# Adding the token rows on TensorE in the last scatter, and a new order of fill work in the second layer

**Profiler page.** How to read it: one execution, slowest core, us unless ns; L and a number is a source line. 1 busy time by engine, 2 the same in 40 slices (tenths; PEclk the granted TensorE clock), 3 DMA queues, 4 the chain that set the end, 5 groups by cost and what they waited for, 6 DMA issues and landing times.

```text
span 1241.1 us, 13752 instructions
## 1 busy us (share of the span) xinstructions
PE 1164.1 (94%) x5533; PEld 515.1 (42%) x5533; DVE 279.8 (23%) x673; ACT 187.7 (15%) x441; POOL 56.4 (5%) x68
## 2 busy tenths in 40 slices
PE   4999999999988899899999999999999998989898
PEld 1445464443423233334344454753434434343333
DVE  1146533121010101021232354312021110202013
ACT  1224322010000000001021343210001100000010
POOL 0412000000000000000013020000000000000000
PEclk9999999999999999999999999999999999999999
DMA  9999999999999999999997559899999999999997
GB/s 375 383 383 375 414 423 429 424 431 427 429 427 427 429 429 428 429 427 429 420 392 259 203 196 397 339 391 413 426 428 428 428 428 428 428 430 428 427 425 296
DMA packets 60084, 494.18 MB, mean 398 GB/s; under 512 B 5490, under 2 KB 6658, under 8 KB 28420
## 3 DMA queue, kind: packets, MB, share of 16 engines
q1 hardware_dynamic: 56992, 485.88, 94.5%
q0 software_dynamic: 2864, 7.46, 1.9%
q10 hardware_dynamic: 180, 0.17, 0.0%
HBM read 490.72 MB, written 3.16 MB: 398 GB/s over the span
## 4 chain that ended last, share of the span: by engine, by line
PE 72%; DMA 24%; issue 2%; ACT 1%; SPq 1%; DVE 1%; POOL 0%; DVEq 0%
PE bank L1190 39%; PE bank L942 12%; DMA ring<-in_w_up 9%; DMA ring<-in_w_gate 7%; DMA ring<-in_w_down 6%; PE bank L952 3%; PE bank L1140 3%; PE bank L898 3%; PE bank L1151 3%; DMA ring<-in_w_in_ab 2%; PE bank L874 2%; PE bank L1216 1%; PE bank L959 1%; PE bank L997 1%; PE bank L1246 1%
## 5 line engine op out<-in xcount | busy, mean ns | idle before, releaser
L1190 PE MATMUL bank<-ring,hT 128*64 128x512 f32 x2520 | 574.3, 606 | 48.0 <-issue 20.1
L1190 PEld LDWEIGHTS bank<-ring,hT 128*64 128x64 f32 x2520 | 191.2, 139 | 401.6 <-issue 392.8
L942 PE MATMUL bank<-ring,hT 128*128 128x512 f32 x320 | 141.8, 600 | 3.1 <-DMA ring<-in_w_in_ab 2.4
L942 PEld LDWEIGHTS bank<-ring,hT 128*128 128x128 f32 x320 | 60.5, 192 | 79.9 <-issue 77.3
L1983 DVE TENSOR_TENSOR work<-work,bank 128x512 f32<-128x512 f32 x56 | 38.5, 688 | 164.0 <-PE bank L1151 163.8
L1976 DVE TENSOR_TENSOR work<-work,bank 128x512 f32<-128x512 f32 x32 | 22.0, 688 | 223.6 <-PE bank L1190 198.8
L1190 PE MATMUL bank<-work,hT 128*64 128x512 f32 x284 | 69.5, 593 | 0.0
L1140 PE MATMUL bank<-work 128*128 128x128 f32 x512 | 60.3, 275 | 0.0
L1140 PEld LDWEIGHTS bank<-work 128*128 128x128 f32 x512 | 58.7, 192 | 1.6 <-issue 1.6
L1519 ACT ACTIVATE hT<-bank 128x512 f32<-128x512 f32 x32 | 19.0, 595 | 256.9 <-PE bank L1246 256.9
L2024 DVE COPY work<-bank 128x512 f32<-128x512 f32 x14 | 9.7, 692 | 207.3 <-PE bank L1190 207.3
(11 more groups left out here) (220 smaller groups left out, 754.4 us busy)
## 6 DMA issues: line engine op xcount, KB each, us to landing
ring<-in_w_gate SPq DMA_DIRECT2D x56, 2048.0 KB, 17.7
ring<-in_w_up SPq DMA_DIRECT2D x50, 2048.0 KB, 17.2
ring<-in_w_down SPq DMA_DIRECT2D x46, 2048.0 KB, 17.0
ring<-in_w_mod SPq DMA_DIRECT2D x23, 2048.0 KB, 11.1
work<-in_w_up SPq DMA_DIRECT2D x8, 2048.0 KB, 15.2
ring<-in_w_down SPq DMA_DIRECT2D x14, 1024.0 KB, 14.7
ring<-in_w_in_c SPq DMA_DIRECT2D x6, 2048.0 KB, 21.1
ring<-in_w_in_ab SPq DMA_DIRECT2D x4, 2048.0 KB, 21.6
```

The costliest lines, as they stand in the source:

```text
L942: ins = pe.matmul(b[:, 0:n], hT[:, c, t * P:(t + 1) * P], w[:, c, 0:n], start=i == 0, stop=i == DC - 1)
L1190: ins = pe.matmul(bank[banks[j]][64 * e:64 * e + 64, :], lhs[:, 4 * h + c, 64 * e:64 * e + 64], weights(e, c, j), start=(h, c) == (0, 0), ...
```

**Timings so far.**

| what | value |
|---|---|
| median of 3 runs | 1244.72 us (1243.37 to 1246.33) |
| the profiled execution, its span | 1242.9 us, 1241.1 us |
| TensorE busy | 1164.1 us (94%) |
| VectorE, ScalarE busy | 279.8 us (23%), 187.7 us (15%) |
| read from and written to memory | 490.72 MB, 3.16 MB |
| DMA share, 200 to 560 us | 1.01 |
| DMA share in 660:680, 680:700, 700:720, 720:740 us | 0.67, 0.69, 0.27, 0.62 |
| DMA share in 740:760, 760:780 us | 1.01, 1.01 |
| DMA share in 796:800, 800:804, 804:808, 812:816 us | 0.92, 0.17, 0.80, 0.64 |
| DMA share from 816 us to 1220 us | 0.98 to 1.02 |

**Reference program.**

```python
for l in range(DEPTH):
    hp, hs = _adaln(xp, norm_mix[l], sh_p, sc_p), _adaln(xs, norm_mix[l], sh_s, sc_s)
    ...  # input projection, attention (with cached keys for xs), output projection
    xp = xp + g_p * op
    xs = xs + g_s * os_
    xp = xp + gf_p * _moe(_adaln(xp, norm_ffn[l], shf_p, scf_p), ...)
    xs = xs + gf_s * _moe(_adaln(xs, norm_ffn[l], shf_s, scf_s), ...)

def _moe(h, ...):          # scores, top 2 of the best group, then for all experts
    hid = silu(h @ w_gate[e]) * (h @ w_up[e]) * gates[e]
    return sum over e of hid @ w_down[e]
```

**Patch.** For the last pair, TensorE first writes `x` into the scatter's four banks by products with the identity (`rows_first`), between the halves of the last down projection, and the scatter then accumulates onto them. In the first layer `shift_logits(1)` moves from between the scatters to just ahead of `rows_first`. The additions `add_last` become copies (`rows_out`); in the first layer ScalarE squares the sample's rows straight from the banks, and in the second layer ScalarE makes the copies. In the second layer the modulation unit (1, 2, 0) moves from turn 1 to turn 0, input unit 4 for t = 0 is done before it, and unit 5 for t = 1 after it; `values` waits only for the input unit that it reads. The transposes of the sample's rows (`hk`, 1) are split into halves and move behind the last output projection. The first product takes the chunks of its left side in another order there, and `keep_busy` is issued less.

```diff
@@ FILL[1]
-        "scores": [("in", 4, 1), ("in", 5, 1)],
-        0: [("in", 4, 0)],
-        1: [("T", 0), ("mod", 1, 2, 0), ("in", 5, 0)],
+        "scores": [("in", 4, 1), ("in", 4, 0)],
+        0: [("mod", 1, 2, 0), ("in", 5, 1)],
+        1: [("T", 0), ("in", 5, 0)],
...
-        7: [("hT", 1, 1), ("wo", 0, 0), ("hk", 1), ("woh", 0), ("woh", 1), ("rt", 1), ("xT",),
-            ("rt", 0), ("hT", 1, 0), ("hk", 0), ("pos",)]}}
+        7: [("hT", 1, 1), ("wo", 0, 0), ("woh", 0), ("woh", 1), ("rt", 1), ("xT",), ("hkh", 1, 0),
+            ("rt", 0), ("hT", 1, 0), ("hkh", 1, 1), ("hk", 0), ("pos",)]}}
@@ TensorE
                 if (l, kind, t) == (1, 1, 0):
-                    keep_busy(5)
+                    keep_busy(2)
...
-                    c = 4 * ((i + 1) % 2) + i // 2
+                    half = (i + 1 + l) % 2
+                    c = 4 * half + i // 2
...
-                if j % BATCHES == 0:
-                    pe.wait_ge(*emptied_by(("qkv", l, IN_UNITS[l] - 1, t)))
+                if l == 0 and j % BATCHES == 0:
+                    pe.wait_ge(*emptied_by(("qkv", 0, 4, t)))
+                elif l == 1 and b % 2 == 0:
+                    pe.wait_ge(*emptied_by(("qkv", 1, 4 + b // 2, t)))
...
-                if l == 1:
-                    pe.wait_ge(mod_emptied, 6)
-                    keep_busy(2)
...
+                def rows_first(n):
+
+                    pe.wait_ge(m["y_added"], 4 * n + 5)
+                    for t in (1, 0):
+                        for h in range(2):
+                            pe.matmul(last_bank(t, h)[:, :], K("ident"), x[:, t, h * UC:(h + 1) * UC], start=True, stop=False)
+
                 def last_scatter():
...
                             pe.matmul(last_bank(t, h)[:, :], GT[:, t, :], ydg[t][:, h * UC:(h + 1) * UC],
-                                      start=True, stop=True).then_inc(m["scattered"], 1)
-                        if (l, t) == (0, 1):
-                            shift_logits(1)
+                                      start=False, stop=True).then_inc(m["scattered"], 1)
...
                         pe.wait_ge(m["ht_ready"], 2 * n + 2)
+                        if l == 0:
+                            shift_logits(1)
+                        rows_first(n)
                         last_product(n, 10, (6, 7), hidT, m["down_half"])
@@ ScalarE
+                end = more * PAIRS + PAIRS
+                if l == 0:
+                    for u in range(2):
+                        act.wait_ge(m["scattered"], 4 * end + u + 1)
+                        act.activation(xn(0, 1)[:, u * UC:(u + 1) * UC], last_bank(1, u)[:, :], ACT.Square,
+                                       accum_out=ss[:, 1 + 4 * u:2 + 4 * u]).then_inc(half_squares if u == 0 else ssq_ready, 1)
+                else:
+                    for t in (1, 0):
+                        for u in range(2):
+                            act.wait_ge(m["scattered"], 4 * end + 2 * (1 - t) + u + 1)
+                            act.activation(x[:, t, u * UC:(u + 1) * UC], last_bank(t, u)[:, :], ACT.Copy).then_inc(x_ready, 1)
@@ VectorE
-                def add_last(n, t, u):
+                def rows_out(n, t, u):
...
-                    dve.tensor_tensor(x[:, t, cols], x[:, t, cols], last_bank(t, u)[:, :], ALU.add).then_inc(x_ready, 1)
+                    dve.tensor_copy(x[:, t, cols], last_bank(t, u)[:, :]).then_inc(x_ready, 1)
...
                 if l == 0:
-                    add_last(end, 1, 0)
-                    add_last(end, 1, 1)
                     gate_down(0, 0)
-                    norm_asked(1, 0, 1)
                     gate_down(0, 1)
+                    first_half_scaled(1, 0, 1)
+                    rows_out(end, 1, 0)
+                    second_half_asked(1, 0, 1)
+                    rows_out(end, 1, 1)
+                    dve.wait_ge(x_ready, 4 + 2)
                     normed_rows(1, 0, 1)
-                    add_last(end, 0, 0)
+                    rows_out(end, 0, 0)
                     modulate(1, 0, 1)
-                    add_last(end, 0, 1)
+                    rows_out(end, 0, 1)
...
                 else:
                     gate_down(0, 0)
                     gate_down(0, 1)
-                    for t in (1, 0):
-                        for u in range(2):
-                            add_last(end, t, u)
```

More of the change, by code:

```diff
@@ L157, in banks_of @@
         return [("hk", l, rest[0], h) for h in range(2)]
+    if kind == "hkh":
+        return [("hk", l) + rest]
     if kind == "rt":
@@ L936, in project @@
                 for i in range(DC):
-                    c = 4 * ((i + 1) % 2) + i // 2
+                    half = (i + 1 + l) % 2
+                    c = 4 * half + i // 2
                     if first and i < 6:
-                        pe.wait_ge(chunk_ready[("dve", "act")[i % 2]], 3 * l + i // 2 + 1)
+                        pe.wait_ge(chunk_ready[("act", "dve")[half]], 3 * l + i // 2 + 1)
                     elif first:
-                        pe.wait_ge(*emptied_by(("hT", l, 0, t, (i + 1) % 2)))
+                        pe.wait_ge(*emptied_by(("hT", l, 0, t, half)))
                     ins = pe.matmul(b[:, 0:n], hT[:, c, t * P:(t + 1) * P], w[:, c, 0:n], start=i == 0, stop=i == DC - 1)
@@ L1060, in logits, with token_rows @@
                     keep_busy(2)
-            def token_rows(l, t):
-                for h in range(2):
+            def token_rows(l, t, halves=(0, 1)):
+                for h in halves:
                     if (l, t, h) == (1, 0, 1):
@@ L1107, in meanwhile @@
                         {"rc": shift_logits, "xT": rows_transposed}[item[0]](l)
+                    elif item[0] == "hkh":
+                        token_rows(l, item[1], item[2:])
                     else:
@@ L1560, in _ @@
             for l in range(LAYERS):
-                norm(l, 0, 1)
                 if l == 0:
+                    norm(0, 0, 1)
                     mod(0, 0)
@@ L1573, in _ @@
                     router(l, 1)
-                token_rows(l, 1)
+                    token_rows(l, 1)
                 norm(l, 1, 0)
@@ L1578, in _ @@
                     router(l, 1)
+                    token_rows(l, 1, (0,))
                 router(l, 0)
@@ L1582, in _ @@
                     mod(1, 1)
+                else:
+                    token_rows(l, 1, (1,))
                 token_rows(l, 0)
@@ L1633, in mod, with first_half_scaled, second_half_asked @@
                     dve.tensor_tensor(wr0, wr[:, :, :], modc[:, l, 3, 0, :].unsqueeze(2).to_broadcast([P, DC, NE]), ALU.mult).then_inc(router_scaled, 1)
+            def first_half_scaled(l, kind, t):
+                dve.wait_ge(half_squares, HALVED.index((l, kind, t)) + 1)
+                then(dve.tensor_scalar(ss[:, 2 + t:3 + t], ss[:, t:t + 1], 1.0 / D, EPS, ALU.mult, ALU.add))
+            def second_half_asked(l, kind, t):
+                dve.wait_ge(ssq_ready, 2 * (2 * l + kind) + 2 - t)
+                dve.scalar_tensor_tensor(out=ss[:, t:t + 1], in0=ss[:, 4 + t:5 + t], scalar=1.0 / D, in1=ss[:, 2 + t:3 + t],
+                                         op0=ALU.mult, op1=ALU.add).then_inc(power_asked, 1)
             def norm_asked(l, kind, t):
                 if halved(l, kind, t):
[L1637 to L1641, removed]
+                    first_half_scaled(l, kind, t)
+                    second_half_asked(l, kind, t)
                     return
@@ L1993, in add_earlier @@
                             ins = dve.tensor_tensor(x[:, t, cols], x[:, t, cols], tmp[:, t, :], ALU.add)
-                    then(ins)
+                    ins.then_inc(m["y_added"], 1)
                 def gate_down(t, u):
                     dve.tensor_tensor(ydg[t][:, u * UC:(u + 1) * UC], bank[6 + u][:, :], gbuf[:, 2 * t + u, :], ALU.mult).then_inc(m["yd_gated"], 1)
-                def add_last(n, t, u):
+                def rows_out(n, t, u):
                     count, cols = 2 * (1 - t) + u + 1, slice(u * UC, (u + 1) * UC)
                     dve.wait_ge(m["scattered"], 4 * n + count)
-                    dve.tensor_tensor(x[:, t, cols], x[:, t, cols], last_bank(t, u)[:, :], ALU.add).then_inc(x_ready, 1)
+                    dve.tensor_copy(x[:, t, cols], last_bank(t, u)[:, :]).then_inc(x_ready, 1)
                 def pair(n, final=False):
```

**Predicted.** Weight transfers bound most of the span, but TensorE's own order bounds where the change acts. Costs of 1.9 us at the end and 2.8 us at the turn, less 0.9 us, gave +3.8 us: 1248.3 us, between 1244.5 and 1251.0.

**Outcome.** The kernel needs nearly the same time, 0.31% more.

The kernel after takes 1247.3 us in the median of 15 executions (1246.74 to 1250.66), the kernel before 1243.8 us beside it (1242.37 to 1246.76). The ratio is 1.0031, 95% interval 1.0024 to 1.0038: 3.5 us, or 0.3%, slower.

The account below looks back on a forecast made before the run.

Parts of the forecast that it names:

- The end: End of the kernel: identity products overfill a 1.42 us gap, 2.0 us spill; copy for addition gains nothing; +1.9 us.
- The turn: Turn of the layers: 3.5 us spill, 0.4 us back from norm's chain, 0.3 us from ScalarE's chunks first; +2.8 us.
- The second layer from the last output projection to the first gather: Second layer: transposes (1.04 us) leave the path, fewer identity fillers precede the gather, which starts about 0.9 us sooner.
- The modulation unit moved ahead: Second layer: its slot frees sooner, but the last input unit's slot comes free when it did; worth nothing.
- The way in which it said it could be wrong: Before 740 us: earlier slots let transfers close idle time, 5 us or more back, 1241 us; chance of faster 0.12.

**Why the prediction was right.**

The forecast was 1248.3 us, slower by 3.8 us; measured are 1247.3 us and 3.5 us. The main cause of the slowdown is what it named: four identity products, which write the token rows into the scatter's banks, 3.5 us of TensorE's time for each set of four, put in front of the last down projection of both layers, where TensorE had only 1.42 us to spare. With them left out, the stretch from the down products just ahead of the last ones to the second layer's first product (the turn of the layers) took 18.44 us in place of 21.96 us, and the stretch from the same mark in the second layer to the end of the kernel 18.93 us in place of 21.10 us: 3.52 and 2.17 us less. The turn done the old way alone brought the time from 1247.3 to 1244.37 us.

Little was won in return, because the work that the products replace did not go away: VectorE's addition from a bank took 0.69 us, and the copy that the bank now needs takes 0.69 us on VectorE or 0.60 us on ScalarE.

Term by term:

- The end: four products of 3.5 us into a gap of 1.42 us, "nothing" from the copies, 1.9 us forecast. The trace shows 21.10 - 19.23 = 1.87 us, so the size was right. It is made of 2.17 us of spill less 0.30 us that the copies did gain. With a second set of four identity products there, the trace's last stretch took 3.36 us more and the median rose by 3.3 us (by 2.7 us against the kernel before measured beside each), so in the trace the gap was used up. In the medians, however, the end done the old way won only 0.5 us (1246.79 us), within the intervals.
- The turn: 2.8 us forecast, 21.96 - 19.21 = 2.75 us in the trace, 2.9 us in the medians when it is undone (that run keeps the new order of chunks). Here two errors cancelled, which is luck. The forecast took 3.5 us to spill over, though 3.5 us of identity products and 1.85 us of the shift's logits into 1.42 us make 3.9 us, and the trace shows 9.00 - 5.07 = 3.93 us. Of this it expected 0.7 us back, and 1.18 us came back, 0.41 us of it (0.3 us forecast) since the second layer's first product takes ScalarE's chunks first. The shift's logits are part of the cost: moved back between the scatters they freed the last down product 1.79 us sooner, but the second layer only 1.06 us, since they then stand ahead of the scatters that the transposes wait behind. The time of that kernel, 1247.14 us, does not show even this.
- The second layer from the last output projection to the first gather: a gain of 0.9 us forecast, 19.66 - 18.94 = 0.72 us in the traces, so direction and size were about right.
- The modulation unit moved ahead: "nothing" was forecast, and this step failed. The prediction asked only when the ring slots come free, and there it was right: the slot of the last input unit is still the one that counts. It did not ask what the modulation unit covered where it had stood. Behind the transposes the next input product needs the bank of a score tile, which ScalarE's exponentials still hold. The unit's 1.85 us had hidden that; without it TensorE waits 1.04 us (0.63 us in one of five traces with this order). With the old fill order put back the wait was gone and the second layer up to its first expert pair took 169.77 us in place of 171.04 us; the whole took 1246.84 us, 0.5 us less, within the intervals.
- The way in which it said it could be wrong, transfers closing part of their idle time before 740 us, did not happen: the DMA shares of the four stretches of 20 us from 660 to 740 us add up to 2.25 before (0.67, 0.69, 0.27, 0.62) and 2.23 after (0.56, 0.74, 0.48, 0.45). The transfers came at other times in it, but no more of them. The 1241 us given for that case would have taken 7 us back, not 5.

The traces sum to 2.75 + 0.57 + 1.87 = 5.2 us, where 0.57 us is the second layer up to its first expert pair (171.04 against 170.47 us; with the same code that stretch took 170.44 to 171.04 us in five traces, so this term may be smaller by up to 0.6 us). The prediction had 3.8 us and the medians say 3.5 us. So the closeness of the total is partly luck: the missed wait was about made up by something that the profiled executions do not show. The 1248.3 us itself is 1.0 us too high, most of it because it starts from the 1244.72 us of three runs, where fifteen gave 1243.8 us.

Slack that the transfers leave in other executions would be an explanation, as a late transfer delays the kernel before at its two gaps and the kernel after only in part. The stretch that the transfers pace did vary between 410.92 and 413.34 us over the traces. It was not tested, and stays open.

Two pages of the Trainium skill bear on the cause. "FP8 and Floating Point Precision", section TensorE Precision Notes, says that a true float32 product goes through the array in four passes. An estimate by it for 512 columns at the full 2.4 GHz is 4 x 512 / 2400 = 0.85 us; the trace agrees within 4%, with 3.53 us for the four identity products of the turn in the chain of waits, 0.88 us each, at a granted clock of 1.00. "PSUM — Partial Sum Buffer", section The four PSUM rules, says that a seed other than zero should go through TensorE by an identity product or be added after the bank is read. The two kernels compared here are these two ways, but for one thing: the kernel before adds while it reads the bank. The page gives no price, and these runs give it: 0.88 us of TensorE for one 128x512 bank and then a copy of 0.60 to 0.69 us, against 0.69 us of VectorE.

**What to carry to other kernels.**

A product that is free of dependencies is not free: before putting it into a gap of TensorE, set its length against the gap itself, and count what spills over behind the last weights at full price. An addition that reads a bank is not saved if a copy of the bank must take its place. When a piece of fill work is moved, look at what it hid where it stood (here an exponential that held a bank), not only at what it releases where it goes. And if part of a layer's result is left out for an experiment, routing behind it changes; leave it out in the last layer only.

**What the runs showed of the hardware.**

- A float32 product of 128x512 with the identity costs as much as any other: 3.68 us for four, as for the four scatter products (3.70 us).
- VectorE takes as long to copy 128x512 float32 out of a bank (0.69 us) as to add it to a tile (0.69 us); ScalarE's copy takes 0.60 us.
- The two stretches of 19 to 24 us that TensorE and its short waits set repeat within 0.03 us between executions and kernels with the same code. The stretch of 171 us in the second layer repeated within 0.6 us, and the stretch of 412 us that the transfers pace varied by 2.4 us. Differences of a microsecond were thus read from the short stretches of a trace with more certainty than from 5 to 26 timed executions.
